# A 31-tap depthwise convolution on TensorE: four shifted input copies, brought through DRAM, in place of products and a fold

**Profile.** The page is one execution under the profiler, slowest core; times in us unless marked ns, Lnnn a source line. Parts: engine busy times, 40 slices in busy tenths (PEclk is TensorE's granted clock), DMA queues, the critical chain, the costliest instruction groups (busy, mean ns, idle before and its releaser), DMA issues.

```text
span 1345.3 us, 16974 instructions
## 1 busy us (share of the span) xinstructions
PE 1269.1 (94%) x6599; PEld 1009.5 (75%) x6600; DVE 1012.8 (75%) x1025; ACT 716.6 (53%) x661; POOL 243.5 (18%) x259
## 2 busy tenths in 40 slices
PE   6999999979999899998999999997999989999897
PEld 5885455967888688876788884697788878887676
DVE  3699656357999698885646999845899878997664
ACT  4001564354877688773640022634578767886464
POOL 2231354101113322210001001100112332220000
PEclk9998999989999899999999999998999999999997
DMA  9879263264999999985470003016599999997301
GB/s 342 308 265 364 95 250 128 64 251 153 357 369 327 341 370 374 370 320 219 131 250 1 1 0 126 8 64 250 181 368 392 330 356 383 382 369 272 144 1 64
DMA packets 121720, 314.13 MB, mean 233 GB/s; under 512 B 9037, under 2 KB 9697, under 8 KB 119585
## 3 DMA queue, kind: packets, MB, share of 16 engines
q1 hardware_dynamic: 105806, 251.94, 51.8%
q0 software_dynamic: 13616, 56.54, 11.7%
q10 hardware_dynamic: 2234, 4.75, 0.9%
HBM read 304.20 MB, written 26.70 MB: 246 GB/s over the span
## 4 chain that ended last, share of the span: by engine, by line
PE 79%; DVE 9%; DMA 4%; ACT 4%; issue 3%; POOL 0%; DVEq 0%; SPq 0%; PEldq 0%; ACTq 0%
PE ps L2382 12%; PE ps L2384 12%; PE ps L2383 12%; PE ps L2070 11%; PE ps L2305 7%; PE ps L2025 4%; DMA ring<-in_w_gate_e 4%; PE ps L2536 2%; PE ps L2170 2%; PE ps L2537 2%; PE ps L2538 2%; PE ps L2602 2%; DVE ring L1441 2%; PE ps L2033 2%; PE ps L2221 1%
## 5 line engine op out<-in xcount | busy, mean ns | idle before, releaser
L2383 PE MATMUL ps<-ring_parts,arena_parts 128*128 128x512 f32 x768 | 300.8, 392 | 0.0
L1748 DVE TENSOR_TENSOR ring_parts<-ring,arena_parts 128x2048 fp32r<-128x2048 f32 x96 | 219.2, 2290 | 34.5 <-ACT arena_parts L1162 33.4
L1748 DVE TENSOR_TENSOR ring_parts<-ring,xnT_parts 128x2048 fp32r<-128x2048 f32 x96 | 218.7, 2289 | 31.0 <-ACT xnT_parts L1162 29.2
L1162 ACT ACTIVATE arena_parts<-ring 128x2048 fp32r<-128x2048 f32 x96 | 183.5, 1917 | 78.1 <-PE ps L2384 54.7
L1162 ACT ACTIVATE xnT_parts<-ring 128x2048 fp32r<-128x2048 f32 x96 | 183.6, 1918 | 69.2 <-PE ps L2384 59.8
L2070 PE MATMUL ps<-xnT,ring 128*128 128x260 f32 x896 | 198.2, 383 | 4.7 <-DMA ring<-in_w_in_ab 2.5
L2070 PEld LDWEIGHTS ps<-xnT,ring 128*128 128x128 f32 x896 | 169.7, 190 | 32.6 <-DVE hT L1397 2.7
L2383 PEld LDWEIGHTS ps<-ring_parts,arena_parts 128*128 128x128 f32 x768 | 145.5, 189 | 29.1
L2382 PE MATMUL ps<-arena_parts 128*128 128x512 f32 x384 | 155.5, 405 | 9.3 <-DVE arena_parts L1752 5.4
L2382 PE MATMUL ps<-xnT_parts,arena_parts 128*128 128x512 f32 x384 | 152.9, 398 | 3.9 <-DVE arena_parts L1752 3.9
L2384 PE MATMUL ps<-arena_parts 128*128 128x512 f32 x384 | 151.7, 395 | 0.0
(11 more groups left out here) (351 smaller groups left out, 1869.6 us busy)
## 6 DMA issues: line engine op xcount, KB each, us to landing
ring<-in_w_gate_e SPq DMA_DIRECT2D x32, 2048.0 KB, 18.2
ring<-in_w_up_e SPq DMA_DIRECT2D x32, 2048.0 KB, 16.9
ring<-in_w_down_e SPq DMA_DIRECT2D x32, 2048.0 KB, 19.0
ring<-in_w_ple_gate SPq DMA_DIRECT2D x4, 2048.0 KB, 8.2
ring<-y_rows SPq DMA_DIRECT2D x16, 512.0 KB, 7.1
ring<-in_w_in_c SPq DMA_DIRECT2D x4, 2048.0 KB, 9.1
ring<-in_w_in_ab SPq DMA_DIRECT2D x3, 2048.0 KB, 44.6
x_rows<-arena ACTq DMA_DIRECT2D x10, 416.0 KB
```

The source lines that it names most:

```text
L1162: nc.scalar.activation(high[hu0 % 4], unit(n)[:, at:at + HU], ACT.Copy).then_inc(s_hi, 1)
L1748: v.tensor_tensor(w_lo, w, high[hu0 % 4].bitcast(F32), ALU.subtract).then_inc(s_lo, 1)
L2383: mm(ps[:, bank, :], x, w_lo, start=False, stop=False)
```

**Starting point.**

- time, median of 3 runs: 1338.0 us (1338.0 to 1339.25)
- profiled execution: 1347.47 us, its span 1345.3 us
- TensorE busy: 1269.1 us, 94% of the span
- VectorE busy: 1012.8 us, 75%
- ScalarE busy: 716.6 us, 53%
- GpSimd busy: 243.5 us, 18%
- chain that ended last: TensorE 79%, VectorE 9%, DMA 4%, ScalarE 4%
- stretch 699.66 to 806.51 us (pointwise): TensorE 106.85 us busy of 106.85, VectorE 85.68 us
- stretch 806.51 to 850.65 us (convolution): TensorE 42.71 us busy of 44.14, VectorE 41.76 us, ScalarE 12.33 us, DMA 0.27 busy

**Task.**

```python
def conformer_conv(h, hist, w_in, w_dw, b_dw, ln_g, ln_b, w_out):
    a, g = jnp.split(h @ w_in, 2, axis=-1)
    u = a * jax.nn.sigmoid(g)
    up = jnp.concatenate([hist.astype(u.dtype), u], axis=1)
    y = lax.conv_general_dilated(up, w_dw[:, None, :].astype(up.dtype), window_strides=(1,), padding='VALID',
                                 dimension_numbers=('NWC', 'WIO', 'NWC'), feature_group_count=D_CONV) + b_dw
    y = jax.nn.silu(layernorm(y, ln_g, ln_b))
    return y @ w_out, up[:, -CONV_HIST:]
```

**Patch.** TensorE convolves five blocks (3 to 7) and VectorE three. Each gated block is stored to DRAM as it is formed and loaded again four times, so that a tile of 32 channels has its four copies, each one column on, in the four groups of 32 partitions (`store_input`, `load_shifted`; both on ScalarE's queue). A product with 128 rows of weights, eight taps apart by four, and 32 output columns then sums the four neighbouring taps by itself, and the fold and the copies out of PSUM (`convp`) go. The tap weights have to stand in the same arrangement; they are turned by 16 small products in the first layer's router (`wq`) and copied by five ScalarE instructions. Of the three buffers for copies the first has a place of its own; the second and third lie in `xnT`, which the pointwise products read.

```diff
-CONV_DVE = 4
+CONV_DVE = 3
+NSH = 4 * QUADS
+SHIFT = TP + 28
...
-    order += [("convp", (CONV_DVE, i), "act") for i in range(2)]
-    for m in range(CONV_DVE, KT):
-        order += [("convp", (m + 1, i), "act") for i in range(2)] if m + 1 < KT else []
-        order += [("conv", m, "act")]
+    order += [("conv", m, "act") for m in range(CONV_DVE, KT)]
...
+        shifted = [first_shifted, by_group(flat_x[:, 0:4 * SHIFT]), by_group(flat_x[:, 4 * SHIFT:7 * SHIFT])]
...
+                def store_input(m):
+
+                    k = m - CONV_DVE
+                    act.wait_ge(s_cu, m + 1)
+                    if k:
+                        act.wait_ge(s_cstore, 16 * k)
+                    at = m * (CPAD + TP) - 1
+                    act.dma_start(c_rows[k], cu.rearrange("p k c -> p (k c)")[:, at:at + SHIFT + 3]
+                                  ).then_inc(s_cstore, 16)
+
+                def load_shifted(m):
+
+                    k = m - CONV_DVE
+                    act.wait_ge(s_cstore, 16 * (k + 1))
+                    if k >= 3:
+                        act.wait_ge(s_dused, k - 2)
+                    groups = 3 if k == 2 else 4
+                    for j in range(4):
+                        rows, src = slice(32 * j, 32 * j + 32), c_rows[k].rearrange("(g c) x -> c g x", g=4)[:, :, j:j + SHIFT]
+                        act.dma_start(shifted[k % 3][rows], src[:, 0:groups, :]).then_inc(s_shift[k % 3], 16)
+                        if k == 2:
+                            act.dma_start(last_group[rows], src[:, 3, :]).then_inc(s_shift[2], 16)
...
                     nc.scalar.activation(csig[:, m % 2, :], csig[:, m % 2, :], ACT.Sigmoid).then_inc(s_csig, 1)
+                    if m > CONV_DVE:
+                        store_input(m - 1)
+                    if m == CONV_DVE + 2:
+                        load_shifted(CONV_DVE)
                     if m >= 5:
                         output_high(m - 5)
-                output_high(3)
-
-                def quad_sums(m):
-                    for i in range(2):
-                        copy_out("convp", (m, i), quads[m % 2][:, 2 * i:2 * i + 2, :], lambda s: s)
...
+                act.wait_ge(s_filled, JOBS[("ca", KT - 1)][0] + 1)
+                load_shifted(CONV_DVE + 1)
+                load_shifted(CONV_DVE + 2)
+                output_high(3)
+                store_input(KT - 1)
                 for m in range(CONV_DVE, KT):
-                    quad_sums(m)
-                    if m > CONV_DVE:
-                        folded(m - 1)
-                folded(KT - 1)
+                    if m + 3 < KT:
+                        load_shifted(m + 3)
+                    folded(m)
...
+                if not layer:
+                    s = fill_wait(pe, "wq", 0)
+                    pe.wait_ge(s_drained["dve"], JOBS[("taps", 0)][2])
+                    for g in range(4):
+                        for j in range(4):
+                            ins = mm(s[32 * j:32 * j + 32, 0, g * QB * QUADS:(g + 1) * QB * QUADS].rearrange(
+                                         "p (m r) -> p m r", m=QB), ident[:, 32 * g:32 * g + 32],
+                                     wdw_padded[:, CONV_DVE:KT, j::4], start=True, stop=True)
+                    filled(ins)
...
                 def quad_products(m):
 
                     k = m - CONV_DVE
-                    s = [fill_wait(pe, "convp", (m, i)) for i in range(2)]
-                    pe.wait_ge(s_cu, m + 1)
+                    source = lambda k, g: last_group if (k, g) == (2, 3) else shifted[k % 3][:, g, :]
+                    s = fill_wait(pe, "conv", m)
                     pe.wait_ge(s_diag, k + 1)
-                    taps4 = diags[k % 2].rearrange("p (r j) c -> p r (j c)", j=4)
+                    pe.wait_ge(s_shift[k % 3], 128 if k == 2 else 64 * (k // 3 + 1))
                     for r in range(QUADS):
                         for g in range(4):
-                            rows = slice(32 * g, 32 * g + 32)
-                            ins = mm(s[g // 2][:, g % 2, :], taps4[rows, r, :], cu[rows, m, 4 * r + 2:4 * r + 2 + TP],
-                                     start=(r == 0), stop=(r == QUADS - 1), tile_position=(32 * g, 0))
+                            ins = mm(s[32 * g:32 * g + 32, 0, :], diags[k % 2][:, QUADS * g + r, :],
+                                     source(k, g)[:, 4 * r:4 * r + TP], start=(r == 0), stop=(r == QUADS - 1))
                     ins.then_inc(s_dused, 1)
                     pe.wait_ge(s_dused, k + 1)
-                    pe.sem_inc(s_filled, 2)
-
-                def fold_quads(m):
-
-                    s = fill_wait(pe, "conv", m)
-                    pe.wait_ge(s_drained["act"], JOBS[("convp", (m, 1))][2])
-                    for j in (3, 2, 1, 0):
-                        for g in range(4):
-                            ins = mm(s[32 * g:32 * g + 32, 0, 3 - j:TP], ident[:, 32 * j:32 * j + 32],
-                                     quads[m % 2][:, g, 0:TP - 3 + j], start=(j == 3), stop=(j == 0),
-                                     skip_group_check=True)
-                    filled(ins)
-
-                quad_products(CONV_DVE)
+                    pe.sem_inc(s_filled, 1)
+
                 for m in range(CONV_DVE, KT):
-                    if m + 1 < KT:
-                        quad_products(m + 1)
-                    fold_quads(m)
+                    quad_products(m)
```

More of the change, by code:

```diff
@@ L45 @@
 QUADS = 8
-CONV_DVE = 4
+CONV_DVE = 3
+NSH = 4 * QUADS
+SHIFT = TP + 28
 GATHERS = 3
+QB = KT - CONV_DVE
 MULT = 1.0 / D
@@ L111, in moe @@
         order.extend(("rows", (layer, i), "act") for i in range(NRT))
+        if not layer:
+            order.append(("wq", 0, "act"))
         order.append(("rank", layer, "dve"))
@@ L183, in decoder_step @@
         q_rows = nc.dram_tensor("q_rows", (TS, 512), F32, kind="Internal").ap()
+        c_rows = [nc.dram_tensor(f"c_rows{k}", (P, SHIFT + 3), F32, kind="Internal").ap() for k in range(KT - CONV_DVE)]
         ps = ctx.enter_context(nc.psum_tensor("ps", [P, 8, 512], F32))
@@ L203, in decoder_step @@
         prm = sb("prm", [P, N_PRM])
-        wdw = sb("wdw", [P, KT, CW])
+        wdw_padded = sb("wdw", [P, KT, CW + 1])
+        wdw = wdw_padded[:, :, 1:CW + 1]
         wpool = sb("wpool", [P, 4, P])
@@ L226, in decoder_step @@
         fold = sb("fold", [P, 32])
+        wq = [t[:, at:at + NSH] for t in (tri, after) for at in range(0, P, NSH)]
         arena, arena_r = sb_parts("arena", [P, 16100])
@@ L366, in decoder_step @@
         acc = ar(KT, T)
-        own_rows = ar(2, D)
+        first_shifted = ar(4, SHIFT)
         ch_rows = shaped(arena[0:120, ar.at:ar.at + 2 * D], (2, D))
-        diags = [ar(4 * QUADS, 32) for _ in range(2)]
+        diags = [ar(NSH, 32) for _ in range(2)]
+        flat_csig = arena[:, ar.at:ar.at + 2 * T]
         csig = ar(2, T)
-        c_row, cs_row = own_rows[0:CHIST, 0, :], own_rows[0:TS, 1, :]
-        cprod = ar(TS * CW)
+        cprod = sq[:].rearrange("p a b -> p (a b)")[:, 0:TS * CW]
         swished_hi = [arena_r[:, at:at + T] for at in [10480 + T * k for k in range(5)] + [7360 + T * k for k in range(3)]]
         flat_x = xnT[:].rearrange("p k t -> p (k t)")
-        quads = [flat_x[:, 2048 * i:2048 * (i + 1)].rearrange("p (a b) -> p a b", a=4) for i in range(2)]
+        by_group = lambda t: t.rearrange("p (g x) -> p g x", x=SHIFT)
+        last_group = sq[:].rearrange("p a b -> p (a b)")[:, TS * CW:TS * CW + SHIFT]
+        shifted = [first_shifted, by_group(flat_x[:, 0:4 * SHIFT]), by_group(flat_x[:, 4 * SHIFT:7 * SHIFT])]
+        c_row, cs_row = flat_csig[0:CHIST, 0:D], flat_x[0:TS, 6 * T:6 * T + D]
         y_tok = shaped(arena[:, 3112:3112 + 5 * D], (5, D))
@@ L402, in decoder_step @@
         s_kq = sem("s_kq")
-        s_hist, s_upz, s_cuz = sem("s_hist"), sem("s_upz"), sem("s_cuz")
+        s_hist, s_upz = sem("s_hist"), sem("s_upz")
         s_kout, s_vout = sem("s_kout"), sem("s_vout")
@@ L409, in decoder_step @@
         s_zv, s_za, s_zw, s_vo = sem("s_zv"), sem("s_za"), sem("s_zw"), sem("s_vo")
-        s_part, s_rows = sem("s_part"), sem("s_rows")
+        s_rows = sem("s_rows")
         s_vxs, s_vgf, s_vpart = sem("s_vxs"), sem("s_vgf"), sem("s_vpart")
@@ L435, in decoder_step @@
         s_gpf, s_gpart, s_gsig = sem("s_gpf"), sem("s_gpart"), sem("s_gsig")
-        s_cin = sem("s_cin")
         s_csig, s_cu = sem("s_csig"), sem("s_cu")
         s_diag, s_dused = sem("s_diag"), sem("s_dused")
+        s_shift = [sem(f"s_shift{i}") for i in range(3)]
+        s_cstore = sem("s_cstore")
         s_acc, s_xc, s_lnx, s_silu = sem("s_acc"), sem("s_xc"), sem("s_lnx"), sem("s_silu")
-        s_accsum = sem("s_accsum")
         s_spdone = sem("s_spdone")
@@ L695, in _ @@
             pool.affine_select(out=own_page[:], in_=own_page[:], compare_op=ALU.is_ge, fill=0.0, base=SUB - 1,
-                               pattern=[[SUB, PAGES]], channel_multiplier=-1).then_inc(s_part, 1)
```

(38 more changed lines are left out.)

**After the run.** Change in run time: +0.89%.

The kernel after the change takes 1352.62 us (median of 4 runs, 1348.88 to 1356.85); the kernel before, on the same chip, 1338.62 us. The ratio is 1.0089, with a 95% interval of 1.0063 to 1.0115: the change makes the kernel slower by about 12 us. The profiled execution took 1348.88 us, its span 1347.2 us.

The account below looks back on a forecast made before the run. TensorE was taken to bound the stretch, VectorE nearly level: 14.3 us of folds less a 7.1 us block leaves some 7 us, less 2 to 4 of waiting, 4 to 5 gained. Forecast 1333.5 us, range 1329.5 to 1340.

Parts of the forecast that it names:

- The blocks: Second layer's convolution on TensorE: five blocks at about 7.1 us each; four folds of 14.3 us go, one block comes.
- VectorE: Convolution between pointwise products and layer norm: VectorE loses about 24.1 us of taps and is no longer near the path.
- The second block's copies: After the last pointwise product: they land some 9 to 11 us after issue, so TensorE waits 2 to 4 us once.
- That later loads hide: Convolution's blocks after the second: loads of their copies hide behind products, so TensorE waits no further.
- Copies pace every block: Convolution: at 15 us a block, four in a row end near 874 us, kernel about 1361 us; chance of slower 0.13.
- Carried to the end: After the convolution: the 4 to 5 us gained last to the kernel's end, since TensorE bounds most of what follows.
- The router's turned weights: First layer's router: turning the tap weights should fill idle TensorE time and cost at most 1 us.

**Why the prediction was wrong.**

**Main cause.** The change lost because the copies come late and TensorE waits for them, and because a side effect slowed work that it doesn't touch. The late copies cost 10.0 us of TensorE's time and so more than the 7 us that the change saves. With both waits mended (weight loads held back, second block loaded early) the same kernel took 1339.77 us in place of 1353.32 us on the same chip, 13.5 us less, of which 10.5 lie in the stretch from the last pointwise product to the output projection (57.1 us in place of 67.6), and was then 3.0 us faster than the kernel before. The side effect, all later buffers lying 32 bytes higher, was worth 5.5 us (2.6 to 8.6) when it alone was put into the kernel before.

**The blocks: right.** Five blocks of products were forecast at about 7.1 us each, from the time of the old tap blocks and folds. They took 7.07 us, with gaps of 0.33 us, wherever the copies were there in time. With the copies of four blocks left out, the stretch from the last pointwise product to the output projection took 57.0 us in place of 64.4: the gain of 7 us that the prediction began its sum with is there.

**VectorE: right.** Without its fourth block it was to leave the path. It ended its taps near 821 us, 27 us before it did in the kernel before.

**The second block's copies: the step that failed in the stretch.** The prediction had them land 9 to 11 us after their issue, beside two weight loads, with one wait of 2 to 4 us. They had landed after 14.3 us, TensorE waited 7.36 us, and as its granted clock had fallen to 0.50 (1.2 GHz) while it stood idle, the block took 9.75 us, 2.7 more. That is 10.0 us in place of 2 to 4, and the stretch ended 2.7 us behind the old one in place of 4 to 5 ahead. The prediction saw the two weight loads but priced the copies by the rows of single kinds of loads, 9.1 us for one of 2,048 KB and 7.1 us for one of 512 KB, and left too little for what the loads cost each other. In the trace of the kernel before, the second of these same two weight loads already landed 14.5 us after its issue, without any copies beside it. After the change 4 MB of weights and the copies went through the same engines, busy at 1.07 throughout, and the copies alone, with the weights held back, kept them as busy at 210 to 213 GB/s as weights do at 393 to 395. With the weights held back the second block could begin 9.0 us after the issue, after a wait of 2.02 us: what was forecast is what the copies take without the weights. The Trainium skill says under "DMA: Bandwidth & Descriptors", section "Issuing engines are not separate DMA queues", that transfers of different issuing engines run on the same DMA engines and interleave; the trace agrees: copies issued by ScalarE's queue landed 9.8 us after their issue in the median beside SyncE's weight loads, and 5.6 us with those held back.

**That later loads hide: nearly right in the change, but with the help of that wait.** The fourth block waited 0.35 us, and 1.42 us in a second trace of the same kernel. With the second block's copies loaded early and nothing else mended, the fourth block waited 3.01 us instead: the wait moves to the next load that meets the weights.

**Copies pace every block (the way to slower that the prediction named): right in kind, wrong in extent.** It had each block need 15 us and the kernel end at 1361 us. The loads did take 9.8 to 20.2 us in the median of a block or two, but in the trace of the change only one wait was longer than 0.4 us.

**"Carried to the end": the step that failed outside the stretch.** The prediction took the rest of the kernel as unchanged. The tap tile was padded from 31 to 32 columns, and with that everything allocated behind it moved by 32 bytes. In the passes over the experts, 32 in the kernel, the step, the time from one pass to the next, went from 17.80 to 18.00 us, in products that no line of the change touches. The kernel before with an unused tile of 32 bytes in each partition, and not one instruction more, showed 18.03 us. An estimate from the steps is 32 times 0.20 to 0.23, some 7 us; the timed runs of that kernel give 5.5 (2.6 to 8.6).

**The router's turned weights: right in the trace, open in the time.** At most 1 us was forecast for turning the weights in the first router. In the trace of the kernel before with all of this part, convolution untouched, the router took 35.8 us up to the first expert product, in the kernel before 36.6. But in the timed runs that kernel took 10.3 us more (7.7 to 12.9), and the shift accounts for 5.5. The other 5 us are not explained. Its trace is 3.0 us longer than that of the shift alone, all of it ahead of the router, where its granted clock was 0.89 over 30 us in place of 1.00. The intervals of the two overlap, and the kernel with both mends holds the same part and does not show them: 7.3 us less in the stretch and 5.5 more for the shift would give -1.8, and -3.0 was measured. Whether the 5 us are the spread of few runs (six of them) or real stays open.

With 2.7 from the stretch and 5.5 from the shift, 8.2 of the 10.2 to 11.9 us that were measured are shown. That is inside the interval of the second measurement (7.1 to 13.3) and just below that of the first (8.4 to 15.4); the rest stays open.

**What to carry to other kernels.**

When a change turns work of an engine into loads, price the loads together with the other loads of that moment, since they share the engines, and not by the row of one kind of load; and add what an idle TensorE pays afterwards at a lower clock. Look at what each later load meets too, since a mended wait moves to the next one. When a kernel changes its buffers, compare stages that it doesn't touch: a steady step that differs can mean that the addresses are part of the change, and an unused tile tests that without an instruction.

**What the runs showed of the hardware.**

Moving buffers by 32 bytes changed the pace of products of 512 columns whose operands are split into two parts (`_parts`, fp32r). Taken from the starts of the records over two steps, neighbouring products begin 228.6 ns apart on average in the kernel before and 232.1 ns apart with the work tile 32 bytes higher, both at the full granted clock. A place 128 bytes above the old one is no better, 18.07 us a step against 17.80. Which property of the address counts, and which operand it is, stays open. The Trainium skill gives 215.7 ns from start to start for back-to-back products of 512 columns at the faster clock, in "TensorE: Matmul & The Clock Gate", section "Wait — 56ns, not 53.3ns?"; the products here are slower than that in both kernels, and by how much depends on the address, so the measurement decides.

Loads of rows of 2,160 bytes, 32 partitions at a time, kept all DMA engines busy at 210 to 213 GB/s, where weight loads of 2,048 KB ran at 393 to 395 GB/s at the same busy share. A byte of such a copy thus cost the engines nearly twice as much as a byte of weights.
